# Moving the third dense slot of two inverse levels ahead of the transpose's update in the recurrent stage

## The edit

In levels 1 and 3 there are three dense slots. Before, they stood behind `ip`, behind `ix` and behind `iy`. After, two stand behind `ip`, one behind `ix`, and `iy` is followed by the next level's `ip` with no slot between. The number of slots, their order among each other and what each holds stay the same. Levels 2 and 4 are not changed; they have one slot behind `ip` and one behind `ix`.

```diff
         for lv in range(1, LEVELS):
             out.append(("ip", j, lv))
             if lv == 2 and j:
                 out += [("gnb", j - 1), ("gnend", j - 1)]
-            out += slot() + [("ix", j, lv)] + slot() + [("iy", j, lv)] + (slot() if lv in (1, 3) else [])
+            out += slot() + (slot() if lv in (1, 3) else []) + [("ix", j, lv)] + slot() + [("iy", j, lv)]
             if lv == 3 and j:
                 out.append(("aoput", j - 1))
```

## The computation

```python
def frame_step(S, inp):
    r_t, w_t, k_t, v_t, kk_t, a_t = inp
    sa = jnp.einsum('bhvk,bhk->bhv', S, -kk_t)
    S = (S * w_t[:, :, None, :]
         + sa[..., None] * (kk_t * a_t)[:, :, None, :]
         + v_t[..., None] * k_t[:, :, None, :])
    o_t = jnp.einsum('bhvk,bhk->bhv', S, r_t)
    return S, o_t
```

```python
proj = h @ w_in[l]
rkv = proj[..., :COL_RKV]
glu_in = proj[..., COL_RKV:COL_RKV + COL_GLU]
```

## The kernel as it stood

| what | value |
|---|---|
| time, median of 3 runs (lowest to highest) | 2040.74 us (2040.23 to 2041.73) |
| the profiled execution's own time; its span | 2034.26 us; 2032.5 us |
| TensorE matmul (PE) busy | 1955.1 us, 96% |
| VectorE (DVE), ScalarE (ACT), GpSimd (POOL) busy | 999.4, 782.9, 919.6 us (49%, 39%, 45%) |
| chain that ended last: PE, DVE, ACT, POOL, issue | 86%, 6%, 2%, 2%, 2% |
| mean granted TensorE clock | 0.985 |

### Profiler output for the unedited kernel

The page is one execution under the profiler, slowest core; times in us unless marked ns, Lnnn a source line. Parts: engine busy times, 40 slices in busy tenths (PEclk is TensorE's granted clock), DMA queues, the critical chain, the costliest instruction groups (busy, mean ns, idle before and its releaser), DMA issues.

```text
span 2032.5 us, 44165 instructions
## 1 busy us (share of the span) xinstructions
PE 1955.1 (96%) x18936; PEld 1542.7 (76%) x18936; DVE 999.4 (49%) x1661; ACT 782.9 (39%) x1274; POOL 919.6 (45%) x750
## 2 busy tenths in 40 slices
PE   6989999999999999998999999999999999999997
PEld 5876667888788888886777777777787888888886
DVE  6334463232641322477787877788435366222312
ACT  4456664223432322334444344434245244322321
POOL 5334365444454545447342344234244445545542
PEclk9899999999899999999999999999999999999999
DMA  8420012533343333331111111111143332233331
GB/s 339 177 83 22 12 52 94 184 110 100 119 130 96 101 94 97 101 130 56 47 53 52 44 46 59 50 41 42 60 140 93 121 98 94 94 97 101 94 104 63
DMA packets 53073, 187.27 MB, mean 92 GB/s; under 512 B 6032, under 2 KB 7184, under 8 KB 52624
## 3 DMA queue, kind: packets, MB, share of 16 engines
q1 hardware_dynamic: 49104, 174.49, 26.7%
q10 hardware_dynamic: 3776, 9.96, 1.3%
HBM read 178.14 MB, written 6.29 MB: 91 GB/s over the span
## 4 chain that ended last, share of the span: by engine, by line
PE 86%; DVE 6%; ACT 2%; POOL 2%; issue 2%; DMA 0%; DVEq 0%; SPq 0%; ACTq 0%; POOLq 0%
PE psum L920 23%; PE psum L921 21%; PE psum L922 21%; PE psum L1073 2%; POOL wlo L796 1%; PE psum L1094 1%; PE psum L931 1%; PE psum L1079 1%; PE psum L934 1%; PE psum L932 1%; DVE psum L2335 1%; PE psum L1392 1%; PE psum L1395 1%; PE psum L1385 1%; PE psum L1112 1%
## 5 line engine op out<-in xcount | busy, mean ns | idle before, releaser
L796 POOL TENSOR_TENSOR wlo<-raw,whi 128x512 fp32r<-128x512 f32 x524 | 716.6, 1388 | 909.1 <-ACT whi L1561 909.1
L920 PE MATMUL psum<-ah,whi 128*128 128x512 f32 x1224 | 509.0, 416 | 2.8 <-POOL ah L806 2.2
L922 PE MATMUL psum<-ah,wlo 128*128 128x512 f32 x1224 | 481.6, 393 | 0.0
L921 PE MATMUL psum<-ah,whi 128*128 128x512 f32 x1224 | 481.2, 393 | 0.0
L1561 ACT ACTIVATE whi<-raw 128x1024 fp32r<-128x1024 f32 x262 | 275.8, 1054 | 323.0 <-PE psum L922 280.9
L920 PEld LDWEIGHTS psum<-ah,whi 128*128 128x128 f32 x1224 | 231.7, 189 | 63.1 <-issue 11.3
L922 PEld LDWEIGHTS psum<-ah,wlo 128*128 128x128 f32 x1224 | 231.6, 189 | 50.7
L921 PEld LDWEIGHTS psum<-ah,whi 128*128 128x128 f32 x1224 | 232.0, 190 | 44.7 <-issue 3.8
L920 PE MATMUL psum<-hidden,whi 128*128 128x512 f32 x472 | 183.8, 389 | 0.0
L922 PE MATMUL psum<-hidden,wlo 128*128 128x512 f32 x472 | 183.6, 389 | 0.0
L921 PE MATMUL psum<-hidden,whi 128*128 128x512 f32 x472 | 183.6, 389 | 0.0
(11 more groups left out here) (415 smaller groups left out, 2943.7 us busy)
## 6 DMA issues: line engine op xcount, KB each, us to landing
raw<-in_w SPq DMA_DIRECT2D x300, 512.0 KB, 3.6
raw_first<-in_w SPq DMA_DIRECT2D x14, 512.0 KB, 9.4
raw_ck<-in_w SPq DMA_DIRECT2D x8, 512.0 KB, 7.0
x<-in_x SPq DMA_DIRECT2D x4, 512.0 KB, 5.7
x_kept<-x ACTq DMA_DIRECT2D x1, 2048.0 KB, 10.3
ao_kept<-ao ACTq DMA_DIRECT2D x8, 256.0 KB, 2.4
aof<-ao_kept ACTq DMA_DIRECT2D x1, 2048.0 KB, 11.0
x<-x_kept ACTq DMA_DIRECT2D x1, 2048.0 KB, 9.3
```

The lines of the kernel that those rows point to most:

```text
L796: pool.tensor_tensor(lo_weight(place(s))[:, c], raw_of(SPLITS[s])[:, c], hi_weight(place(s)).bitcast(F32)[:, c], ALU.subtract).then_inc(lo ...
L920: pe.matmul(dst, wh, h_, start=first, stop=False)
L921: pe.matmul(dst, wh, l_, start=False, stop=False)
L922: return pe.matmul(dst, wl, h_, start=False, stop=last)
```

## Expected

The prediction took TensorE to bound the recurrent stage, with the amount of work unchanged. Saving 0.27 us at each of 16 places, 4.3 us, gave 2036.5 us, 0.21% under before; the range was 2034.0 to 2040.2 us.

## Timing with the edit

Run time stayed within half a per cent, up by 0.45%.

The kernel became slower: 2048.22 us (median of 5, 2047.42 to 2050.99) against 2040.23 us (median of 5, 2037.92 to 2041.73). The ratio is 1.0045, with a 95% interval from 1.0025 to 1.0065. The forecast had been 2036.5 us.

What follows compares the result with a forecast made beforehand.

Steps and rivals of the forecast that it cites:

- the seams: Between dense and small matmuls, levels 1 and 3: 0.27 us saved a place, 16 places, 4.3 us.
- the change counts by what it does to TensorE's own sequence: Recurrent stage: TensorE bounds it, so with equal work only the order of its own matmuls changes the time; 4.3 us saved.
- a few unexplained ones: Gaps in the inverse's groups on TensorE, at most 0.9 us each, with no wait on another engine; no term in the sum.
- new waits look unlikely: Next masked product: ScalarE's 0.38 us copy of the inverse comes in time, as level 2 already shows; no cost.
- The risk that was named: Back-to-back small groups: 0.9 us gaps at half of 16 places lose 7.2 us, giving about 2043.6 us; no chance stated.

## Review

### Why the prediction was wrong

The prediction gave 2036.5 us, 4.3 us faster than before; the kernel takes 2048.2 us, 8 us more. The main cause is that TensorE ran out of instructions more often. In the recurrent stage it stopped, inside groups of small matmuls and with nothing to wait for, for 13.4 us after the change against 5.0 us before. Besides, the group norm's spread, 16 matmuls in the second level of the inverse, got a new wait of 4.8 us in all.

**What held: the seams.** The prediction was that each of 16 places saves 0.27 us by joining two dense stretches and two small groups. The stretch from level 1 to level 2 fell from 7.90 to 7.58 us in tiles without a stop. With half of the small matmuls left out, which takes the stops away, a place was worth about 0.23 us. So 3.7 to 4.3 us were saved, about as forecast.

**The step that failed: "the change counts by what it does to TensorE's own sequence", with the gaps as a few unexplained ones, put at nothing in the sum.** The chain of waits had TensorE nearly always busy, and I took its pace for the pace of its matmuls. In the inverse its pace is also that of its instructions. A group of 64 matmuls with their weight loads is 128 instructions in 0.68 us, and instructions arrive in packets of 256. In the trace after, around a stop of 1.49 us at 1109.12 us, the packets began 4.4 to 4.9 us apart (1097.5, 1102.4, 1106.8 and 1111.6 us). The changed order runs two groups back to back in two more places of each tile, a whole packet's worth in 1.3 us, and calls for instructions sooner by all that the seams save. The stops at packet borders went from 5.0 us (5.3 us in a second execution) to 13.4 us.

That these stops are the supply of instructions is shown in three ways. Each of them lies at the same place modulo 256 in TensorE's instructions, and when all instructions were moved 128 places on, the stops left the matmuls in which they had been and were at that place again. Each of them ends 1.1 to 1.6 us after the end of a packet of 256 instructions. And with half of the small matmuls left out, every packet came at least 2.1 us ahead of its use and the stops are 0.2 us in either order. That they are the main loss is shown by the same kernels: with half left out, the changed order (with the PSUM banks handed out as before) takes 2003.9 us against 2003.1 us, so the loss of 0.5% is gone. The seams' gain does not show there either: TensorE waits for copies of VectorE in that kernel, 0.65 us in each of six tiles, which takes it up.

**The second failure: "new waits look unlikely".** I checked the copies that the inverse itself needs, and those held. I did not follow the rotation of the PSUM banks, which goes by the order of the work. It made the group norm's spread wait for a sigmoid of the next tile, 0.83 us in each of six tiles and 4.8 us in all. But this alone is not the cause of the measured time: with the banks handed out as before, the wait was gone and the kernel took 2051.6 us, 0.50% above the kernel before (0.30 to 0.69%), no better than the change itself (0.45%). Stops at packet borders were 16.8 us there. How much of the measured 8 us the wait makes up stays open.

**The risk that was named was the right one.** The prediction's way to the other side was a gap of 0.9 us at half of the places by back-to-back groups, 7.2 us in all, with 2043.6 us. The stops rose by 8.4 us. It was given too little weight: the range ended at 2040.2 us, below the time of this rival. The trace before held what was needed: gaps inside groups where nothing can be waited for, always at the same count of instructions, and an instruction queue with packets of 256.

The sum, from one profile each: stops +8.4 us, bank +4.8 us, seams about -3.7 us, together +9.5 us against the 8.0 us between medians. For the change in level 3 alone the same sum gives 3.8 us, where 2.0 us were measured, so it holds to a few us. The two profiles themselves are of executions 16.7 us apart, and 7.2 us of that are not in the sum; in the longer one the lower level of TensorE's granted clock lasted 79 us in all, in the shorter one 61 us. The clock is not what makes the change slower: at the same mean granted clock of 0.984, two runs of the changed kernel took 2048.2 us each and seven of the kernel before 2036.7 to 2040.9 us.

### What to carry to other kernels

A stage of many tiny matmuls can be bound by the supply of instructions while the profile shows TensorE busy; gaps marked "issue" inside a group of like instructions, at a fixed count of instructions, tell of it. Here packing small groups more tightly lost more to this than it gained at the seams (8.4 us of stops against some 4 us), and leaving out half of the small matmuls took the stops away in either order. And when work is moved in a list that also hands out buffers, follow the rotation: an instruction can come to wait for a buffer's last user with which it has nothing to do.

### What the runs showed of the hardware

TensorE's instructions come by DMA in packets of 16,384 bytes, which is 256 instructions, and TensorE resumed 1.1 to 1.6 us after the packet's end in all the gaps at these borders in six traces. The longest such stop lasted 2.5 us, in the run with all instructions moved 128 places on. The Trainium skill, "Runtime: NRT & Kernel Launch", section "Instruction fetch mechanics", tells of the same 16 KiB blocks of 256 instructions and says that the cost of crossing a boundary is "mostly hidden". The blocks agree with the trace; hidden it is not here, where the stops came to 5.0 us in one stage before the change and 13.4 us after it.
